# A hybrid decoder trunk on one core: low-rank products between the blocks of k and v, and the sampled tokens' recurrent unit prepared inside v

**Profiler page.** The page is one execution under the profiler, slowest core; times in us unless marked ns, Lnnn a source line. Parts: engine busy times, 40 slices in busy tenths (PEclk is TensorE's granted clock), DMA queues, the critical chain, the costliest instruction groups (busy, mean ns, idle before and its releaser), DMA issues.

```text
span 1983.8 us, 46534 instructions
## 1 busy us (share of the span) xinstructions
PE 1702.3 (86%) x20338; PEld 1550.4 (78%) x20338; DVE 668.1 (34%) x903; ACT 685.4 (35%) x1106; POOL 618.3 (31%) x320
## 2 busy tenths in 40 slices
PE   4977869999989965898868888888795999998994
PEld 4965769999989955796647666665495999998994
DVE  2145472222223344304153444433255222222324
ACT  4145334333322122322244445443225333322122
POOL 2323433333333331232142222220133333333331
PEclk8987979999999987999978999999597999999997
DMA  8410122222223213221100001000221222222221
GB/s 248 92 30 1 54 93 64 85 85 85 85 80 88 79 51 115 64 71 47 35 3 14 14 15 26 15 10 10 81 74 43 80 79 85 85 79 83 81 65 48
DMA packets 236120, 125.88 MB, mean 63 GB/s; under 512 B 49211, under 2 KB 233068, under 8 KB 235828
## 3 DMA queue, kind: packets, MB, share of 16 engines
q1 hardware_dynamic: 227202, 108.91, 19.5%
q10 hardware_dynamic: 8786, 14.98, 2.3%
HBM read 116.33 MB, written 12.64 MB: 65 GB/s over the span
## 4 chain that ended last, share of the span: by engine, by line
PE 70%; issue 14%; DVE 8%; POOL 4%; ACT 3%; ACTq 1%; POOLq 0%; DVEq 0%
PE ps L675 52%; POOL wl L537 3%; PE ps L999 1%; PE ps L880 1%; PE ps L989 1%; PE ps L1079 1%; ACT S L1459 1%; DVE xl L2047 1%; DVE x L1888 1%; PE ps L1090 1%; POOL x L555 1%; DVE mf L2041 1%; DVE S L1972 1%; PE ps L1069 1%; PE ps L913 1%
## 5 line engine op out<-in xcount | busy, mean ns | idle before, releaser
L537 POOL TENSOR_TENSOR wl<-raw,wh 128x1024 fp32r<-128x1024 f32 (+1 forms) x172 | 452.8, 2634 | 832.3 <-ACT wh L1347 832.3
L675 PE MATMUL ps<-xh,wh 128*128 128x288 f32 x2112 | 457.4, 298 | 92.1 <-DVE xl L2047 40.0
L1347 ACT CAST wh<-raw 128x1024 fp32r<-128x1024 f32 (+1 forms) x172 | 190.2, 1108 | 816.3 <-PE ps L675 816.3
L675 PE MATMUL ps<-xl,wh 128*128 128x288 f32 x2112 | 454.0, 297 | 0.0
L675 PE MATMUL ps<-xh,wl 128*128 128x288 f32 x2112 | 453.2, 296 | 0.0
L675 PEld LDWEIGHTS ps<-xh,wh 128*128 128x128 f32 x2112 | 341.9, 190 | 99.8 <-issue 83.4
L675 PEld LDWEIGHTS ps<-xl,wh 128*128 128x128 f32 x2112 | 343.0, 190 | 0.0
L675 PEld LDWEIGHTS ps<-xh,wl 128*128 128x128 f32 x2112 | 342.5, 190 | 0.0
L675 PE MATMUL ps<-hh,wh 128*128 128x288 f32 x704 | 152.8, 299 | 11.3 <-DVE hl L1919 11.3
L1914 DVE TENSOR_TENSOR lnw<-lnw,ps 128x576 f32<-128x576 f32 x44 | 33.2, 754 | 383.7 <-PE ps L675 366.6
L675 PE MATMUL ps<-hl,wh 128*128 128x288 f32 x704 | 152.3, 298 | 0.0
(11 more groups left out here) (330 smaller groups left out, 2244.2 us busy)
## 6 DMA issues: line engine op xcount, KB each, us to landing
raw<-in_ffn_w_gu SPq DMA_DIRECT2D x88, 512.0 KB, 3.8
raw<-in_ffn_w_down SPq DMA_DIRECT2D x32, 704.0 KB, 4.5
raw<-in_rwkv_w_rkv SPq DMA_DIRECT2D x24, 512.0 KB, 3.6
raw<-in_attn_w_qkv SPq DMA_DIRECT2D x24, 256.0 KB, 3.7
...
```

What stands on the lines that cost most here:

```text
L537: nc.gpsimd.tensor_tensor(wl[:, s, 0:ph.kb, :], raw[:, s, 0:ph.kb, :], wh[:, s, 0:ph.kb, :].bitcast(F32), ALU.subtract).then_inc(raw_free, 1)
L675: out = mm(ps[:, 2 * a + b, 0:TH], w[:, s, k, :], o[:, k0 + k, t0:t0 + TH], start=(first and k == 0 and w is wh and o is high), stop=(last ...
L1347: nc.scalar.copy(wh[:, s, 0:ph.kb, :], raw[:, s, 0:ph.kb, :]).then_inc(hi_done, 1)
```

**Timings so far.**

| what | before |
|---|---|
| three runs, us | 1989.69, 1992.39, 1993.96 (median 1992.39) |
| profiled execution, us | 1985.63, of which the span is 1983.8 |
| granted TensorE clock, mean over the span | 0.922 |
| PE busy | 1702.3 us (86%), 20338 matmuls |
| PE weight load busy | 1550.4 us (78%) |
| VectorE busy | 668.1 us (34%) |
| ScalarE busy | 685.4 us (35%) |
| GpSimd busy | 618.3 us (31%) |
| chain that ended last | PE 70%, waiting for nothing that shows 14%, DVE 8%, POOL 4%, ACT 3% |

**Reference program.**

```python
def layer_norm(x, g, b):
    mu = xf.mean(-1, keepdims=True)
    var = jnp.square(xf - mu).mean(-1, keepdims=True)
    return ((xf - mu) * lax.rsqrt(var + LN_EPS) * g + b).astype(x.dtype)
...
xx = jnp.concatenate([x_prev[:, None], x[:, :-1]], axis=1) - x
xr, xw, xk, xv, xa, xg = (x + xx * mix[c] for c in range(6))
r = xr @ w_rkv[0]
k = xk @ w_rkv[1]
v = xv @ w_rkv[2]
w = -jax.nn.softplus(-(w0 + jnp.tanh(xw @ w1) @ w2)) - 0.5   # w1: 1024 x 64
a = jax.nn.sigmoid(a0 + (xa @ a1) @ a2)                      # a1: 1024 x 64
g = jax.nn.sigmoid(xg @ g1) @ g2                             # g1: 1024 x 160
```

**Change tried.**

1. Norms. The root's reciprocal becomes Ln and Exp on ScalarE; VectorE's reciprocal and GpSimd's `centre` go, and VectorE subtracts the mean from all eight blocks, three ahead and the rest between the multiplications. In norm 1 r's first operand (`mt`, `xl`) is made in the same loop, block by block.
2. Transfers. The low-rank weights are loaded by SP behind r's first two slabs (before: by ScalarE ahead of r), and the copy of `x` to memory goes from ScalarE to SP behind r.
3. Low-rank products. `g`'s stand between the blocks of k's first slab; those of `w` and `a` between the blocks of v's first slab, paired on the two column halves. A block of `w` and `a` fills both halves of `mf`. The transposes of the shift rows go ahead of r's last two slabs.
4. Unit 0. `lora2(0)` stands behind v's slabs 2 and 3, `kk_sum(0)` behind 4 and 5; the other engines' preparation of unit 0 stands inside v too, and the slots run from 1. `hats` shares `sout`'s memory and unit 0's `bt` that of `outs_s`.
5. Slots. `sigmoids` goes from chunk step 0 to 1, `decays` from 1 to 2, and VectorE's `cumulated` from the end of step 0 to step 2.
6. Attention. GpSimd instead of VectorE writes the sink column (`sink_column`), and ScalarE records `probs_turned` ahead of `exps`.

```diff
+            def lora_weights():
+                sp.wait_ge(ev("ln_x"), 2 * KB)
+                sp.dma_start(w1s, ins["rwkv_w1"].rearrange("a (k p) n -> p (a k) n", p=P)).then_inc(ev("lora_w_in"), 16)
+                sp.dma_start(a1s, ins["rwkv_a1"].rearrange("a (k p) n -> p (a k) n", p=P)).then_inc(ev("lora_w_in"), 16)
+                sp.dma_start(g1s, ins["rwkv_g1"].rearrange("a (k p) n -> p (a k) n", p=P)).then_inc(ev("lora_w_in"), 16)
...
+            square(PH["r"], ins["rwkv_w_rkv"][0, 0], after_first=lora_weights)
+            sp.dma_start(scratch["x"], x[:]).then_inc(ev("x_moved"), 16)
...
             for u, unit in enumerate(ATT):
+                if u >= 1 and u + 2 < len(ATT):
+                    sink_column(u + 2)
...
-            def centre(i_ln):
-                pool.wait_ge(ev("ln_mu"), i_ln + 1)
-                for j in range(KB // 2, KB):
-                    nc.gpsimd.tensor_tensor(x[:, j, :], x[:, j, :], lnw[:, 0, :], ALU.subtract).then_inc(ev("ln_sub"), 1)
...
-            for name in ("r", "k", "v"):
+            for name in ("r", "k"):
...
+                    if k == kb - 1:
+                        out.then_inc(wslot_free, 1)
+                    if between is not None:
+                        between(k)
...
-            def lora_in(step, products):
-                for k in range(KB):
-                    pe.wait_ge(ev("mf"), KB * step + k + 1)
-                    for w, part, bank in products:
-                        for b, t0 in halves:
-                            out = mm(ps[part, bank + b, 0:TH], w(k), mf[:, k % 2, t0:t0 + TH], start=(k == 0), stop=(k == KB - 1))
-                    out.then_inc(ev("mf_used"), 1)
...
+            def lora_g(k):
+                if k == 0:
+                    pe.wait_ge(ev("lora_w_in"), 16 * 6)
+                    pe.wait_ge(ev("sh_taken"), 1)
+                pe.wait_ge(ev("mf"), k + 1)
+                for cols, part, bank in ((slice(0, P), slice(0, P), 4), (slice(P, L_GATE), slice(0, L_GATE - P), 6)):
+                    for b, t0 in halves:
+                        out = mm(ps[part, bank + b, 0:TH], g1s[:, k, cols], mf[:, k % 2, t0:t0 + TH], start=(k == 0), stop=(k == KB - 1))
+                out.then_inc(ev("mf_used"), 1)
+            def lora_wa(k):
+                if k == 0:
+                    pe.wait_ge(ev("lora_out"), 1)
+                pe.wait_ge(ev("mf"), KB + 2 * k + 2)
+                for b, t0 in halves:
+                    for w, part, own in ((w1s, top, 0), (a1s, low, 1)):
+                        out = mm(ps[part, 4 + b, 0:TH], w[:, k, :], mf[:, own, t0:t0 + TH], start=(k == 0), stop=(k == KB - 1))
+                out.then_inc(ev("mf_used"), 1)
...
+            product("r", "r", before_last=shift_rows)
+            product("k", "k", between=lora_g)
...
+            product("v", "v", between=lora_wa, after={1: lambda: lora2(0), 2: lambda: kk_sum(0)})
+            pe.wait_ge(acc_free, PH["v"].m1 + 2)
...
+                nc.scalar.preload_act_table_set("natural_log_exp_and_others")
                 act.wait_ge(ev("ln_var"), i_ln + 1)
-                A(lnw[:, 1, :], lnw[:, 1, :], ACT.Sqrt, bias=const("eps")[:, 0:1]).then_inc(ev("ln_sd"), 1)
-                for j in range(KB):
-                    act.wait_ge(ev("ln_hat"), KB * i_ln + j + 1)
-                    A(x[:, j, :], x[:, j, :], ACT.Identity, bias=col(shift_row, j), scale=col(gain, j)).then_inc(ev("ln_x"), 1)
-                    if i_ln in (0, 2):
+                A(lnw[:, 1, :], lnw[:, 1, :], ACT.Ln, bias=const("eps")[:, 0:1]).then_inc(ev("ln_log"), 1)
+                act.wait_ge(ev("ln_log"), i_ln + 1)
+                A(lnw[:, 1, :], lnw[:, 1, :], ACT.Exp, scale=-0.5).then_inc(ev("ln_rsd"), 1)
+                for j in range(KB + 2):
+                    if j < KB:
+                        act.wait_ge(ev("ln_hat"), KB * i_ln + j + 1)
+                        A(x[:, j, :], x[:, j, :], ACT.Identity, bias=col(shift_row, j), scale=col(gain, j)).then_inc(ev("ln_x"), 1)
+                    if j < KB and i_ln in (0, 2):
                         act.wait_ge(ev("ln_x"), KB * i_ln + j + 1)
                         A(xh[:, j, :], x[:, j, :], ACT.Copy).then_inc(op_hi, 1)
+                    if j >= 2 and i_ln == 1:
+                        act.wait_ge(ev("mt"), j - 1)
+                        A(xh[:, j - 2, :], mt[:, j % 2, :], ACT.Copy).then_inc(op_hi, 1)
...
+            product("v", take_into(vv), after_first=decay_and_rate_in,
+                    after={1: prepared_sigmoids, 2: prepared_decays, 3: lambda: chunk_decays(0)})
...
                     if c == 0:
                         if A2:
                             token_major(a, 0, "tb", "tok_b")
-                        if A1:
-                            sigmoids(i)
                     elif c == 1:
                         if A2:
                             token_major(a, 1, "tkk", "tok_k")
                         if A1:
+                            sigmoids(i)
+                    elif c == 2:
+                        if A2:
+                            level_y(a, 2)
+                        if A1:
                             decays(i)
-                    elif c == 2 and A2:
-                        level_y(a, 2)
                     elif c == 3:
...
+                def less_mean(j):
+                    V.tensor_tensor(x[:, j, :], x[:, j, :], mean, ALU.subtract).then_inc(ev("ln_sub"), 1)
+                def scaled(j):
+                    dve.wait_ge(ev("ln_sub"), KB * i_ln + j + 1)
+                    V.tensor_tensor(x[:, j, :], x[:, j, :], var, ALU.mult).then_inc(ev("ln_hat"), 1)
...
-                for j in range(KB // 2):
-                    out = V.tensor_tensor(x[:, j, :], x[:, j, :], mean, ALU.subtract)
-                link(out)
-                dve.wait_ge(ev("ln_sd"), i_ln + 1)
-                link(V.reciprocal(tmp, var))
-                for j in range(KB):
-                    if j >= KB // 2:
-                        dve.wait_ge(ev("ln_sub"), KB // 2 * i_ln + (j - KB // 2 + 1))
-                    V.tensor_tensor(x[:, j, :], x[:, j, :], tmp, ALU.mult).then_inc(ev("ln_hat"), 1)
...
+                for j in range(3):
+                    less_mean(j)
+                dve.wait_ge(ev("ln_rsd"), i_ln + 1)
+                for j in range(KB + 2):
+                    if j < KB:
+                        scaled(j)
+                    if j + 3 < KB:
+                        less_mean(j + 3)
+                    if i_ln in (0, 2) and 1 <= j <= KB:
                         dve.wait_ge(op_hi, KB * OP["f0" if i_ln == 0 else "f1"] + j)
                         split_low(j - 1)
-                    if i_ln == 1 and j >= 1:
+                    if i_ln == 1 and 1 <= j <= KB:
                         shift(j - 1)
-                if i_ln in (0, 2):
...
+                        V.scalar_tensor_tensor(mt[:, (j - 1) % 2, :], xx[:, j - 1, :], col(R_MIX, j - 1), x[:, j - 1, :],
+                                               ALU.mult, ALU.add).then_inc(ev("mt"), 1)
+                    if i_ln == 1 and j >= 2:
+                        dve.wait_ge(op_hi, KB * OP["r"] + j - 1)
+                        dve.wait_ge(ev("mt"), j - 1)
+                        V.tensor_tensor(xl[:, j - 2, :], mt[:, j % 2, :], xh[:, j - 2, :].bitcast(F32), ALU.subtract
+                                        ).then_inc(op_ready, 1)
...
-            def mix(operand=None, plain=None):
-                if operand and operand[0]:
-                    dve.wait_ge(wslot_free, PH[("", "r", "k")[operand[0]]].n1 + 2)
+            def mix(step, row, plain):
+                dve.wait_ge(wslot_free, PH[("", "r", "k")[step]].n1 + 2)
                 for j in range(KB + 1):
-                    if j < KB and operand:
-                        V.scalar_tensor_tensor(mt[:, j % 2, :], xx[:, j, :], col(R_MIX + operand[1], j), x[:, j, :],
+                    if j < KB:
+                        if j >= 2:
+                            dve.wait_ge(op_ready, KB * (2 + step) + j - 1)
+                        V.scalar_tensor_tensor(mt[:, j % 2, :], xx[:, j, :], col(R_MIX + row, j), x[:, j, :],
                                                ALU.mult, ALU.add).then_inc(ev("mt"), 1)
-                    if j < KB and plain:
-                        step, c = plain
-                        if step or j >= 2:
-                            dve.wait_ge(ev("mf_used"), KB * step + j - 1)
-                        V.scalar_tensor_tensor(mf[:, j % 2, :], xx[:, j, :], col(R_MIX + c, j), x[:, j, :], ALU.mult, ALU.add
-                                               ).then_inc(ev("mf"), 1)
-                    if j >= 1 and operand:
-                        step = operand[0]
+                    if j >= 1:
                         dve.wait_ge(op_hi, KB * (2 + step) + j)
                         dve.wait_ge(ev("mt"), KB * step + j)
                         V.tensor_tensor(xl[:, j - 1, :], mt[:, (j - 1) % 2, :], xh[:, j - 1, :].bitcast(F32), ALU.subtract
```

(33 more changed lines are left out.)

218 lines of the change are left out of this document (121 added, 97 removed).

**Outcome.** The kernel now needs 2.5% less time.

The changed kernel takes 1943.94 us (median of four runs, 1940.4 to 1947.77), the kernel before 1993.18 (median of four, 1989.69 to 1999.21). The ratio is 0.975, with a 95% interval of 0.972 to 0.978. The forecast was 1957 in a range of 1940 to 1978. The profiled execution takes 1941.7, its span is 1939.9, 43.9 shorter than before.

What follows compares the result with a forecast made beforehand. TensorE, busy 86% of the span, was taken as the bound, so edits count where it waits. Terms -7 - 6 - 5 - 7 + 6 + 28 - 34 - 10 = -35 from 1985.63 give 1950.6, plus 6.8 to the median: 1957, range 1940 to 1978.

Steps and rivals of the forecast that it cites:

- likeliest case: The sum of all terms as it stands, with v's handshake nearer the low clock: 1957, band 1945 to 1967, chance 0.50.
- rival B: In v's first slab the handshake stays at the high clock: 28 becomes 17, total 1946, chance 0.16.
- Norm 1 and r: Norm 1 through r: earlier multiplications and blocks, part given back in r; -7 us, bounds -11 to -1.
- r to k: k's first slab with g between its blocks: TensorE sets a cycle of 3.05; +6 us, bounds +3 and +11.
- end of v: End of v to the second unit: g and unit 0's preparation moved earlier, 40.4 becomes 6.6; -34 us (-30 to -36).
- norm 3: Last norm, no GpSimd split behind it: reciprocal gone, some subtractions added; -5 us (-8 to -3).
- rival C: Low-rank groups: each change of width costs some 0.2 us, 32 passages add 6, total 1963; chance 0.10.
- Attention: PT copy ahead of exps helps one unit in two, sink copy gives 1; -7 us, bounds -12 and 0.
- k to v: v's first slab: VectorE and TensorE alternate in a handshake, nearer the low clock; +28 us, bounds +17 and +35.
- D: v's pair products: no overlap on the column halves, +47 us there, total 1976; chance 0.07.
- Slots: Moving cumulated frees 15.9 us of waits for uc, sigmoids and table load take 4.5 to 6; -10 (-16 to 0).
- Norms 0 and 2: Reciprocal gone, subtractions added, a lock by GpSimd's split of 2.1 us; -3 us each.

Runs made afterwards that it cites:

- v_four: Changed kernel with four buffers instead of two for the mixed operands of w and a; end of k to end of v 76.7 us instead of 106.6.
- a_order: Kernel before with only ScalarE's probs_turned recorded ahead of exps; attention 88.3 us of 100.5.
- a_sink: Kernel before with only the sink column written by GpSimd instead of VectorE; attention 98.8 us of 100.5.
- v_fill: Changed kernel with 12 unread matmuls behind each pair group in v's first slab; end of k to end of v 93.7 us instead of 106.6.
- s_slots: Kernel before with only the slots' three moves (sigmoids, decays, scan); slots 413.0 us, against 425.0 and 425.8 unmoved on the same chip.
- s_sig: Changed kernel with the sigmoids back in chunk step 0; slots 411.4 us against 410.4.
- n_pool: Changed kernel with GpSimd waiting for the norm's sums ahead of the weight split; wait for the sums 10.2 us instead of 16.5 over four norms.

**Why the prediction was right, and where its sizes were off.**

The direction and the range hold, and so does the mechanism of the likeliest case. Its size was short: -35 was forecast and the medians differ by -49.2, so the median lies 13 under the forecast of 1957 and 1 under the 1945 at which the band of the likeliest case began. By the time alone rival B, 1946 with the handshake at the high clock, would fit better; the trace rules it out, since v's first slab ran at 0.50. So errors of opposite sign offset one another in the total. Point by point:

- **Norm 1 and r, r to k, end of v, norm 3** came within 1 us: -6.5 for -7, +5.5 for +6, -33.8 for -34, -4.6 for -5. The first has luck in it: in six other profiles where this stage is untouched norm 1 and r took 92.5 to 95.9, which would be -7.1 to -3.7. Its working has a step that doesn't follow, too: -8.2 from 738.78 is 730.6 and not 732.7. Measured from the end of feed-forward 0 the first multiplication came 11.7 later, where 732.7 meant 10.6, and the last `xl` ended 41.4 later, where 762.9 meant 40.8.
- **Changes of width (rival C).** In k's first slab the cycle is 3.05 (815.13 to 818.18 from block to block), the forecast's 0.8 and 2.25. That doesn't show that a change of width is free, because the 2.25 came from `g`'s rows before, which hold the same changes. The single records show the price. At a granted clock of 1.00 a plain fp32 record of 288 columns follows the one before it by 0.242 us where the width stays. Where it goes from 128 to 32 the next two follow by 0.336 and 0.267, 0.12 more; where it goes from 32 back to 128 the next follows by 0.336 and the one behind it by 0.239 instead of 0.133, 0.20 more. A cycle in k pays 0.32, or 2.5 us in eight, and `g` paid the same behind v before. From 128 to 64 in v it is 0.14 at the full clock (v_four). So the prediction's reading "no drain shows there" is wrong: it set 0.281, a distance between starts, against 0.295, a quarter of 1.18, which also holds the last record's tail (0.41), and it counted 64 changes where 64 records have 16 groups of four. The rule of the Trainium skill, "TensorEngine Tiling (Array Packing)", section Key Properties, that a change of mode drains TensorE, agrees with these distances. C was right that a change costs, about as much as its 0.2, and wrong to add 6 us: the sum already held k's part.
- **Attention** was mis-sized: 13 x 0.91 / 2 + 1 = 7, and a_order and a_sink measure 12.2 and 1.7. One unit in two does wait, and the idle time fell by 7.3; what the term left out is the 4.9 by which the busy time fell at the higher clock.
- **k to v** was mis-sized by the blend of the two clocks: taken +28, measured +33.0, near the bound of +35 for the low clock throughout. The cycle was forecast as 5.1 or 7.1 and measured as 6.98. v_fill shows that the idle time in the cycle held the clock, v_four that the handshake made the idle time. That the halves overlap (against D) holds: eight records take 2.19 at the low clock, 0.27 each, where `w` alone took 0.53 (12 in 6.38).
- **Slots.** The 15.9 for `uc` were about right (14.5 went in s_slots), though the prediction's "2.65 us or so, 14 times" is not: 18.9 in 14 waits, of which six are long, 15.1 together. The 6 taken off for the sigmoids were not there; by s_sig's idle time they had the wrong sign. In idle time the moves are worth 10, as forecast. -12.4 is the length by which s_slots is shorter than the two on its chip; the other 7 of the profiled -19.7 were in no term.
- **Norms 0 and 2** were forecast at -3 each and gave -5.1 (less the 6.4 of the profiled execution's luck) and -4.0; the lock of 2.1 is there (n_pool).
- **The sum.** By the edits as measured it is -13.8 - 5.1 - 4.0 - 4.6 - 6.5 + 5.5 + 33.0 - 33.8 - 12.4 = -41.7, where -35 was forecast: attention, the norms and the slots gave 12 more than taken, v's slab cost 5 more. The 6.8 between the profiled execution and the median was rightly added back, since 6.4 of it was feed-forward 0's short distance between records.
- **Open.** The medians differ by 49.2 (52.7 on the last chip), 7.5 more than -41.7. The profiles put 7 of it into the slots, 430.1 before against 410.4, where s_slots gives 12.4. The idle time says that the whole change takes 16 there and the moves 10; in eight profiles of the changed kernel's slots it was 54.7 to 59.4, and 65.4 in the ninth (v_fill). That points at unit 0's early preparation or another part of the change for some 6, but no run tests it. Nor is it settled which executions get the 130.0 ns distance.
